# Attention in three key groups: score banks, exponentials and turns in another order

## The diff under test

The keys of a latent job form three groups, 512, 512 and 256, each with its own two score banks, semaphores, partial maxima and partial sums. VectorE takes three maxima and one small reduction for the row maximum, and one small reduction for the sum. ScalarE's copies of turned tiles stand between the groups' exponentials. TensorE issues the third group's scores after the second turn of the job before, and both late turns ahead of all its value products. Small tiles move to make room for the third partial results; that part of the diff is left out.

```diff
     jobs = [(qt, h) for qt in range(NT) for h in range(HEADS)]
     NJ = len(jobs)
-    SPLIT = 768
-
-    def early_keys(qt, h):
+    GROUPS = ((0, 512), (512, LAT), (LAT, LAT + PAST))
+
+    def group_keys(qt, h, g):
 
         if qt == LT:
-            return [(0, m.aqk[:, 4 + h, LAT:TOK])]
-        return [(0, m.aqk[:, 4 + h, 0:512]), (512, m.aqk[:, 4 + h, 512:SPLIT])]
-
-    def late_keys(qt, h):
-        return [] if qt == LT else [(0, m.aqk[:, 4 + h, SPLIT:LAT]), (256, m.kctx[:, h, :])]
+            return m.aqk[:, 4 + h, LAT:TOK]
+        return m.kctx[:, h, :] if g == 2 else m.aqk[:, 4 + h, GROUPS[g][0]:GROUPS[g][1]]
 
...
+    banks = [m.ps[:, 1024 * g:1024 * (g + 1)].rearrange("p (mp x) -> p mp x", mp=2)[:, :, 0:b - a]
+             for g, (a, b) in enumerate(GROUPS)]
...
         @block.tensor
         def _(pe):
-            def score(cols, banks, qt, h, done):
-                for col, keys in cols:
-                    for mp in range(2):
-                        r = slice(mp * DQ, (mp + 1) * DQ)
-                        last = nc.tensor.matmul(banks[:, mp, col:col + keys.shape[1]], m.aqk[r, h, qt * P:(qt + 1) * P],
-                                                keys[r], start=True, stop=True)
-                last.then_inc(s[done], 1)
-
-            def early(n):
-
-                if n >= NJ:
+            def score(n, g):
+
+                if n >= (n_late if g else NJ):
                     return
+                qt, h = jobs[n]
                 if n:
-                    pe.wait_ge(s["early_probs"], 2 * n)
-                score(early_keys(*jobs[n]), banks_early, *jobs[n], "early_scores")
-
-            def late(n):
-                if n >= n_late:
-                    return
-                if n:
-                    pe.wait_ge(s["late_probs"], 2 * n)
-                score(late_keys(*jobs[n]), banks_late, *jobs[n], "late_scores")
+                    pe.wait_ge(s[f"probs{g}"], 2 * n)
+                keys = group_keys(qt, h, g)
+                for mp in range(2):
+                    r = slice(mp * DQ, (mp + 1) * DQ)
+                    last = nc.tensor.matmul(banks[g][:, mp, 0:keys.shape[1]], m.aqk[r, h, qt * P:(qt + 1) * P],
+                                            keys[r], start=True, stop=True)
+                last.then_inc(s[f"scores{g}"], 1)
 
             def turn(n, r):
                 if n < 0 or n >= NJ or r >= len(rounds(jobs[n][0])):
...
-            early(0)
-            late(0)
+            for g in range(3):
+                score(0, g)
             for n in range(NJ + 1):
-                early(n + 1)
-                late(n + 1)
+                score(n + 1, 0)
+                score(n + 1, 1)
                 turn(n - 1, 1)
-                values(n - 1, 0)
+                score(n + 1, 2)
                 turn(n - 1, 2)
-                values(n - 1, 1)
-                values(n - 1, 2)
+                for r in range(3):
+                    values(n - 1, r)
                 turn(n, 0)
...
@@ -967,28 +955,31 @@
 
                 if n >= NJ:
                     return
-                dve.wait_ge(s["early_scores"], n + 1)
+                dve.wait_ge(s["scores0"], n + 1)
                 if n >= n_late:
-                    nc.vector.tensor_reduce(m.nmax[:, n, :], banks_early[:, :, 0:CTX], AX.X, ALU.max, negate=True)\
+                    nc.vector.tensor_reduce(m.nmax[:, n, :], banks[0][:, :, 0:CTX], AX.X, ALU.max, negate=True)\
                         .then_inc(s["peak"], 1)
                     return
-                st.done(nc.vector.tensor_reduce(m.part[:, n % 2, 0, :], banks_early[:, :, 0:SPLIT], AX.X, ALU.max, negate=True))
-                dve.wait_ge(s["late_scores"], n + 1)
-                st.then_wait(dve, nc.vector.tensor_reduce(m.part[:, n % 2, 1, :], banks_late[:, :, :], AX.X, ALU.max,
-                                                          negate=True))
-                nc.vector.tensor_tensor(m.nmax[:, n, :], m.part[:, n % 2, 0, :], m.part[:, n % 2, 1, :], ALU.min)\
+                for g in range(3):
+                    if g:
+                        dve.wait_ge(s[f"scores{g}"], n + 1)
+                    st.done(nc.vector.tensor_reduce(m.part[:, n % 2, :, g], banks[g], AX.X, ALU.max))
+                dve.wait_ge(s["step"], st.n)
+                nc.vector.tensor_reduce(m.nmax[:, n, :], m.part[:, n % 2], AX.X, ALU.max, negate=True)\
                     .then_inc(s["peak"], 1)
 
             def combine(n):
                 qt = jobs[n][0]
                 p = m.prob[:, n % 2, :, 0:nkeys(qt)]
-                dve.wait_ge(s["early_probs"], 2 * (n + 1))
+                dve.wait_ge(s["probs0"], 2 * (n + 1))
+                total = m.sums[:, n, :, 0]
                 if n < n_late:
-                    dve.wait_ge(s["late_probs"], 2 * (n + 1))
-                    c.then_wait(dve, nc.vector.tensor_tensor(m.sums[:, n, 0, :], m.sums[:, n, 0, :], m.sums[:, n, 1, :],
-                                                             ALU.add))
-                c.then_wait(dve, nc.vector.reciprocal(m.rsum[:, n, :], m.sums[:, n, 0, :]))
-                c.then_wait(dve, nc.vector.scalar_tensor_tensor(m.mix[:, n:n + 1], m.sums[:, n, 0, 0:1], m.lam[:, 3:4],
+                    dve.wait_ge(s["probs1"], 2 * (n + 1))
+                    dve.wait_ge(s["probs2"], 2 * (n + 1))
+                    total = m.total[:, n, :]
+                    c.then_wait(dve, nc.vector.tensor_reduce(total, m.sums[:, n], AX.X, ALU.add))
+                c.then_wait(dve, nc.vector.reciprocal(m.rsum[:, n, :], total))
+                c.then_wait(dve, nc.vector.scalar_tensor_tensor(m.mix[:, n:n + 1], total[:, 0:1], m.lam[:, 3:4],
                                                                 m.rsum[:, n, 1:2], ALU.mult, ALU.mult))
 
                 for a, b in ((0, 512), (512, LAT + PAST)) if qt < LT else ((0, CTX // 2), (CTX // 2, CTX)):
@@ -1002,20 +993,18 @@
 
         @block.scalar
         def _(act):
-            def probs(n, late):
-                if n >= (n_late if late else NJ):
+            def probs(n, g):
+                if n >= (n_late if g else NJ):
                     return
-                if not late:
+                if g == 0:
                     act.wait_ge(s["peak"], n + 1)
                     if n >= 2:
                         act.wait_ge(s["turned"], first_round[n - 1])
-                a, b = (SPLIT, LAT + PAST) if late else (0, SPLIT if n < n_late else CTX)
-                banks = banks_late if late else banks_early
+                a, b = GROUPS[g] if n < n_late else (0, CTX)
                 for mp in range(2):
-                    nc.scalar.activation(m.prob[:, n % 2, mp, a:b], banks[:, mp, 0:b - a], ACT.Exp,
-                                         bias=m.nmax[:, n, mp:mp + 1],
-                                         accum_out=m.sums[:, n, int(late), mp:mp + 1])\
-                        .then_inc(s["late_probs" if late else "early_probs"], 1)
+                    nc.scalar.activation(m.prob[:, n % 2, mp, a:b], banks[g][:, mp, 0:b - a], ACT.Exp,
+                                         bias=m.nmax[:, n, mp:mp + 1], accum_out=m.sums[:, n, mp, g:g + 1])\
+                        .then_inc(s[f"probs{g}"], 1)
 
             def take(n, r):
                 if n < 0 or n >= NJ or r >= len(rounds(jobs[n][0])):
@@ -1035,13 +1024,15 @@
                 nc.scalar.activation(m.o_att[:, qt, h * DV:(h + 1) * DV], m.ps[:, 3584:3584 + DV], ACT.Identity,
                                      scale=m.rsum[:, n, 0:1]).then_inc(s["row_out"], 1)
 
-            probs(0, False)
+            probs(0, 0)
             for n in range(NJ + 2):
-                probs(n, True)
+                probs(n, 1)
+                take(n - 1, 0)
                 out(n - 2)
-                for r in range(3):
-                    take(n - 1, r)
-                probs(n + 1, False)
+                probs(n, 2)
+                take(n - 1, 1)
+                take(n - 1, 2)
+                probs(n + 1, 0)
```

More of the change, by code:

```diff
@@ L868, in attention @@
     n_late = LT * HEADS
-    banks_early = m.ps[:, 0:2048].rearrange("p (mp x) -> p mp x", mp=2)
-    banks_late = m.ps[:, 2048:3072].rearrange("p (mp x) -> p mp x", mp=2)
-    with stage(nc, m, "spectra_loaded", "z_loaded", "early_scores", "late_scores", "step", "peak", "early_probs", "late_probs", "ratio", "combined",
+    banks = [m.ps[:, 1024 * g:1024 * (g + 1)].rearrange("p (mp x) -> p mp x", mp=2)[:, :, 0:b - a]
+             for g, (a, b) in enumerate(GROUPS)]
+    with stage(nc, m, "spectra_loaded", "z_loaded", "scores0", "scores1", "scores2", "step", "peak", "probs0", "probs1", "probs2", "ratio", "combined",
                "turned", "taken", "valued", "row_out") as (block, s):
@@ L2325, in build @@
         m.aT = view(22528, 2, (LAT + PAST) // P, P)
-        m.nmax, m.rsum, m.sums = view(50176, 40, 2), view(50256, 40, 2), view(50336, 40, 2, 2)
-        m.mix = view(50496, 40)
-        m.part = view(50536, 2, 2, 2)
```

(3 more changed lines are left out.)

## The computation

```python
def _diff_attention(q, k, v, lam):
    ...
    def block(qblk):
        s = jnp.einsum('bhmqd,bhmkd->bhmqk', qblk, k) * scale
        p = jax.nn.softmax(s, axis=-1)
        a = p[:, :, 0] - lam * p[:, :, 1]
        return jnp.einsum('bhqk,bhkv->bhqv', a, v)
```

## The kernel as it stood

| what | before |
|---|---|
| median of 3 runs | 4403.12 us (4402.25 to 4411.92) |
| the profiled execution | 4408.75 us, span 4407.0 us |
| attention, first layer | about 775 to 1015 us of the span |
| in 800 to 1000 us (200 us): PE, DVE, ACT busy | 178.36, 153.37, 145.47 us |
| granted TensorE clock there | 0.99 |

### One profiled run, no edit

How to read it: one execution, slowest core, us unless ns; L and a number is a source line. 1 busy time by engine, 2 the same in 40 slices (tenths; PEclk the granted TensorE clock), 3 DMA queues, 4 the chain that set the end, 5 groups by cost and what they waited for, 6 DMA issues and landing times. The chain is left out here.

```text
span 4407.0 us, 57543 instructions
## 1 busy us (share of the span) xinstructions
PE 3977.7 (90%) x24410; PEld 3164.0 (72%) x24410; DVE 1684.2 (38%) x2928; ACT 1054.5 (24%) x2384; POOL 160.4 (4%) x96
## 2 busy tenths in 40 slices
PE   7799999888985999999887999989889679999996
PEld 2366885676545999999734668757665379999995
DVE  4335842677534111111143368327774331111111
ACT  1252211673020111111113422117720101111112
POOL 0000002000000000000000000010000000000000
PEclk8899999998997999999988999999989889999998
DMA  5511120102226777887454111210023358787774
GB/s 189 214 35 51 44 72 22 62 1 102 95 87 226 269 269 273 287 286 257 161 204 173 39 47 41 79 68 7 1 102 118 130 189 281 278 287 264 273 273 173
DMA packets 322543, 664.03 MB, mean 151 GB/s; under 512 B 22055, under 2 KB 60583, under 8 KB 320241
## 3 DMA queue, kind: packets, MB, share of 16 engines
q1 hardware_dynamic: 310480, 617.36, 38.6%
q0 software_dynamic: 9216, 33.56, 3.3%
q10 hardware_dynamic: 2592, 9.44, 0.5%
HBM read 594.24 MB, written 66.08 MB: 150 GB/s over the span
## 5 line engine op out<-in xcount | busy, mean ns | idle before, releaser
L2020 PE MATMUL ps<-arena 128*128 128x144 f32 x8192 | 1015.0, 287 | 10.3 <-DVE arena L2180 10.3
L2020 PEld LDWEIGHTS ps<-arena 128*128 128x128 f32 x8192 | 1008.1, 190 | 17.9 <-DVE arena L2180 17.9
L384 PE MATMUL ps<-arena 128*128 128x384 f32 x1920 | 630.6, 489 | 10.3 <-PEq L84 10.3
L384 PEld LDWEIGHTS ps<-arena 128*128 128x128 f32 x1920 | 365.3, 192 | 259.3 <-issue 15.7
L2044 PE MATMUL ps<-arena 128*128 128x144 f32 x4096 | 507.1, 286 | 0.0
L2044 PEld LDWEIGHTS ps<-arena 128*128 128x128 f32 x4096 | 503.6, 190 | 0.0
L2191 DVE TENSOR_TENSOR arena<-arena,ps 128x144 f32<-128x144 f32 x256 | 77.9, 304 | 920.2 <-ACT arena L2096 920.2
L2096 ACT ACTIVATE arena<-ps 128x144 f32<-128x144 f32 x256 | 74.5, 291 | 1011.6 <-PE ps L2020 1011.6
L381 PE MATMUL ps<-arena 128*128 128x256 f32 x1152 | 255.4, 379 | 0.0
L2180 DVE TENSOR_SCALAR arena<-ps,mod 128x128 f32<-128x128 f32 x256 | 87.1, 403 | 435.5 <-PE ps L2000 435.5
L526 ACT ACTIVATE arena<-ps 128x384 f32<-128x384 f32 (+1 forms) x192 | 86.2, 449 | 690.4 <-PE ps L384 464.1
(11 more groups left out here) (306 smaller groups left out, 3864.8 us busy)
## 6 DMA issues: line engine op xcount, KB each, us to landing
arena<-in_w_gate SPq DMA_DIRECT2D x64, 2048.0 KB, 8.0
arena<-in_w_up SPq DMA_DIRECT2D x64, 2048.0 KB, 14.1
arena<-in_w_down SPq DMA_DIRECT2D x64, 2048.0 KB, 12.3
arena<-in_w_mod SPq DMA_DIRECT2D x24, 2048.0 KB, 14.5
arena<-in_w_in SPq DMA_DIRECT2D x28, 1024.0 KB, 5.2
arena<-in_dft_units SPq DMA_DIRECT2D x48, 512.0 KB, 6.9
arena<-x_rows SPq DMA_DIRECT2D x29, 512.0 KB, 6.2
arena<-in_x SPq DMA_DIRECT2D x18, 512.0 KB, 6.1
```

The lines of the kernel that those rows point to most:

```text
L384: last = nc.tensor.matmul(m.ps[:, at:at + TC], m.Wr[:, slot % 2, k, jj * P:(jj + 1) * P], m.hT[:, k, q * TC:(q + 1) * TC], start=(k == 0), ...
L2020: last = nc.tensor.matmul(m.ps[:, at:at + CAP], m.wbuf[:, 2 * h + which, k, q * P:(q + 1) * P], m.xe[:, e % 2, k, :], start=(k == 0), stop ...
```

## Expected

A ring through TensorE and VectorE, not one full engine, sets the 6.72 us job period; 0.25 to 0.34 us less over 64 latent jobs saves 16 to 22 us, giving 4385 us, range 4375 to 4398.

## On the chip

About level: a run takes 0.45% less time than it did.

| what | before | after |
|---|---|---|
| median | 4406.41 us (7 runs) | 4388.31 us (7 runs, 4381.48 to 4394.19) |
| ratio to before, 95% interval | | 0.9955 (0.9943 to 0.9967) |
| span of the profiled execution | 4407.0 us | 4387.9 us |
| one latent job | 6.72 us | 6.38 us |

The kernel became 0.45% faster, by 18 to 20 us. The median before is 4406.41 us here, from all runs taken beside the change; the forecast started from the earlier three.

The account below looks back on a forecast made before the run.

Parts of the forecast that it names:

- Time and period: Latent attention jobs: the period falls by 0.25 to 0.34 us to about 6.4 us, the kernel to 4385 us.
- First link: Score start to first maximum, 1.61 us before: 512 instead of 768 keys cut the matmuls ahead by a third, about 0.43 us.
- The third maximum: VectorE's row maximum: two reductions become three, and the extra start costs about 0.1 us a job.
- TensorE's new waits: TensorE waits for the third group's exponentials and the last turn's copy: 0.4 us, inside the 0.68 us idle before.
- The score bank that is free sooner: The short exponential, 0.69 us against 0.90 us, lets the score bank go about 0.4 us sooner.
- ScalarE's six exponentials: Six exponentials for four add some 0.4 us of work, expected to fit as ScalarE waits for TensorE and the maxima.
- the account of the order: Third scores follow a copy and the output; the last turn loses the value products hiding its copy: a cost on TensorE.
- slower case: Late ScalarE exponentials and copies push TensorE's new waits past 0.9 us; 0.25 us a job brings 4419 us; slower: chance 0.06.

## Afterwards

### Why the prediction was right, and where its account fell short

The main cause: the first score group shrank from 768 to 512 keys, so VectorE starts the row maximum 1.17 us after the scores start, not 1.61 us, in a ring (scores, maxima, combination of the maps, first turn, next scores) that set every job. With the changed kernel's second score group made in two halves, and the first maximum made to wait for one of them, so for 768 keys again, the kernel took 4425.88 us and a job's period went from 6.38 to 6.88 us, as this one link went from 1.17 to 1.68 us. The new order of copies and turns gives nothing by itself: with the two groups of before it took 4426.08 us, 0.47% more than before. But it keeps a second ring, on ScalarE, under 6.38 us. In the changed kernel the last copy starts 0.62 us ahead of the next exponential (871.98 to 872.60), which waits for VectorE; with three groups in the order of before 0.28 us was enough, so ScalarE has about 0.34 us to spare (an estimate).

- Time and period: 4385 us and about 6.4 us a job were forecast; 4388.31 us and 6.38 us were measured (6.72 us a job before).
- First link: 0.43 us less was forecast, as a third of the matmuls ahead of the first maximum, and 0.44 us was measured. The forecast did not say how long it took those matmuls to be; a third of the whole link of 1.61 us would have been 0.54 us.
- The third maximum was put at about 0.1 us; the maxima grew by 0.07 us and the small operations behind them by 0.03 us.
- TensorE's new waits were put at 0.4 us, without working, inside 0.68 us of idle time. On the 6.04 us that TensorE was busy before this makes 6.44 us, more than the period that was measured; with the waits and the changed matmul shapes together it is at most 0.34 us (an estimate). No idle time is shown ahead of the first turn any more, so TensorE, too, has no visible room left, and a still shorter first link may gain nothing further (not run).
- The score bank that is free sooner: exponentials of 512 columns take 0.69 us against 0.90 us for 768, as forecast, but this alone bought nothing, since the period grew one for one when only the first maximum was held back. Whether the gain would stand without it was not run.
- ScalarE's six exponentials: some 0.4 us more work was forecast; where six run one behind the other, with the three groups in the order of before, it is 3.54 us from the start of the first to the start of what follows the last (868.29 to 871.83); four took 3.10 us (871.25 to 874.35 in the trace of the kernel before), so it is 0.44 us more. For the cost of one, the Trainium skill's page "ScalarE: Activation LUTs", section "Rules for kernel authors", has about 0.3 us and 0.83 ns for each element; this case's trace agrees, as 897 ns for 768 and 689 ns for 512 columns make 0.81 ns a column and 0.27 us to start.

The step that failed is the account of the order. The forecast said of ScalarE's extra work that, since ScalarE waits for TensorE and for the maxima, "this should fit"; and it booked the new order as a cost alone, as the last turn "no longer has value products ahead of it to hide the copy". The exponentials do fit in the changed kernel, but the runs show that this order makes the room for them. The forecast left out that ScalarE takes its work in order, with the next exponentials behind the last copy. Its slower case, exponentials and copies that run late, was laid to the new order; the runs showed it with the old one.

With the three groups, but scores, copies, turns and products in the order of before, the exponentials did not fit: the last copy ended after the row maximum, a ring on ScalarE (exponentials, output, three copies, two waits for turns) took 6.58 us, and the kernel came to 4399.28 us, 7 us of gain by its ratio of 0.9983. With the changed kernel's first value products put back between the late turns ScalarE waited 1.35 us ahead of the last copy and the kernel took 4412.08 us, slower than before the change. With the order of before but ScalarE's output copy, 0.25 us of each job, moved to VectorE it took 4391.68 us at 6.47 us a job, which shows that ScalarE's own work bound the old order; only 0.11 of the 0.25 us came, as a turn then waited for TensorE's earlier scores. On such order the Trainium skill's page "PSUM — Partial Sum Buffer", section "Engine vs sequencer instructions", says that ScalarE's and VectorE's queues are strictly first in, first out. The trace of the three groups in the order of before agrees: an exponential started 0.28 us after the start of the last copy, though the operation that closes its maximum had started 0.72 us earlier and takes 0.16 us.

So the total was right because the change as a whole has both halves: the gain named in the forecast, and the order that makes room for it on ScalarE, which the forecast had booked only as a price. The room on ScalarE was assumed and not added up; that it was there is luck as far as the forecast goes.

In the table the old order is that of scores, copies, turns and products in the kernel before; all rows but the third have three groups.

| kernel | period, us | 64 x the period's change, us | measured by the ratio, us |
|---|---|---|---|
| the change | 6.38 | -22 | -20 |
| three groups, old order | 6.58 | -9 | -7 |
| two groups, new order | 6.98 | +17 | +21 |
| first maximum held to 768 keys | 6.88 | +10 | +17 |
| products between the late turns | 6.81 | +6 | +7 |
| old order, output on VectorE | 6.47 | -16 | -14 |

The measured column is the ratio less one, times the time of before (4406 to 4407 us). Five of the six agree within about 4 us. The kernel with the held maximum came out 7 us above its estimate of 10 us, which lies just under its interval (11 to 23 us). In its profiled execution the two attention stages took 233.7 and 233.9 us from first to last exponential, where they took 228.2 and 228.8 us before: together about 11 us more, as estimated. The stretch between the stages took 1961.1 us against 1955.3 us, and it went from 1953.9 to 1961.1 us in the seven kernels; no run isolated why.

### What to carry to other kernels

When no engine is full, add up the links of the ring that closes each period, engine by engine, and do it for every engine's own fixed order as well: the gain of shortening one ring ends where the next one binds (here 6.38 us was wanted, and 6.58 us came with the order of before). What looks like a harmless reordering may be what keeps a second ring short, so price an order by when it lets the in-order engine behind it start its next critical instruction, not only by the waits that it adds.

### What the runs showed of the hardware that was not expected

The changed kernel's 256-column exponentials took 506 ns on average, 25 ns over the 481 ns that the 768 (897 ns) and 512 (689 ns) column ones of before give by a straight line. The same output copy of 128x128 took a median of 378 ns before, 387 ns after the change and 400 ns with the three groups in the order of before; no run isolated why.
